# Halving the runs: tiles of U, V and the stored gate matrices in two transfers of 4 KB runs instead of one of 8 KB

## The edit

Every U tile and every V tile is loaded by two `dma_start`s, each with half of what lies in a partition (4 KB). The gate matrices are stored in eight parts instead of four. The counts that the consumers wait for are doubled, since each `dma_start` adds 16. Buffers, the order on the queue and the computation stay.

```diff
+def halves_of(n):
+
+    return slice(0, n // 2), slice(n // 2, n)
...
                 if isinstance(then, UFirst):
                     for t in range(2):
-                        sp.dma_start(then.raw[t][:], then.src[t]).then_inc(then.u_in[t], 16)
+                        for cut in halves_of(KD):
+                            sp.dma_start(then.raw[t][:, cut, :], then.src[t][:, cut, :]).then_inc(then.u_in[t], 16)
...
-    EARLY, PARTS = (B_END - A_END) * EACH, 4
+    EARLY, PARTS = (B_END - A_END) * EACH, 8
...
                 def load_u(t, r, half):
                     sp.wait_ge(u_lo, t - 1)
-                    sp.dma_start(u_raw[r % 2], u_dram[t]).then_inc(u_in[r % 2], 16)
+                    for cut in halves_of(KD):
+                        sp.dma_start(u_raw[r % 2][:, cut, :], u_dram[t][:, cut, :]).then_inc(u_in[r % 2], 16)
...
-                    for part in ((0, 1), (2,), (3,), ())[r % 4] if n >= 0 else ():
+                    for part in ((0, 1, 2, 3), (4, 5), (6, 7), ())[r % 4] if n >= 0 else ():
                         keep_g(n, part)
...
-                    sp.dma_start(v_raw[r][:], v_dram[t]).then_inc(v_in[r], 16)
+                    for e in range(UB):
+                        sp.dma_start(v_raw[r][:, e, :], v_dram[t][:, e, :]).then_inc(v_in[r], 16)
...
-                    split_u(t, t, 16 * (t // 2 + 1))
+                    split_u(t, t, 32 * (t // 2 + 1))
...
-                        low_v(i * 2 + r, r, i * 16 + 16)
+                        low_v(i * 2 + r, r, i * 32 + 32)
...
                     if s in (3, 5):
-                        pool.wait_ge(v_in[s // 4], 32)
+                        pool.wait_ge(v_in[s // 4], 64)
```

More of the change, by code:

```diff
@@ L1580, in _ @@
                                 act.dma_start(keys[h % 2][:], keys_dram[h + 2]).then_inc(keys_in[h % 2], 16)
-                    split_u(t + AHEAD, t + AHEAD, 16 * ((t + AHEAD) // 2 + 1))
+                    split_u(t + AHEAD, t + AHEAD, 32 * ((t + AHEAD) // 2 + 1))
                     for e in range(UB):
@@ L1646, in _ @@
                     if t in (NU - 3, NU - 2):
-                        low_v(t - NU + 3, t - NU + 3, 16)
+                        low_v(t - NU + 3, t - NU + 3, 32)
                 act.wait_ge(dot_ok, NS)
```

## The program it belongs to

```python
def peer_layer(xn, w_pq, sub_keys, expert_u, expert_v):
    ...
    s_top, i_top = lax.top_k(scores, PEER_TOPK)          # 8 heads, 16 of 128 keys on each of two sides
    ...
    best, pos = lax.top_k(cand, PEER_TOPK)               # 16 of the 256 pairs
    idx = jnp.take_along_axis(cand_idx, pos, axis=-1)
    gate = jax.nn.softmax(best, axis=-1).astype(xn.dtype)
    ...
    def expert_block(args):
        xb, ib, gb = args
        u = expert_u[ib]
        h = jax.nn.gelu(jnp.einsum('lkd,ld->lk', u, xb), approximate=False)
        return jnp.einsum('lk,lkd->ld', gb * h, expert_v[ib])
```

## Where the time went without the edit

| | |
|---|---|
| time, median of three runs | 2964.28 us |
| span of the profiled execution | 2959.8 us (timed runs of the kernel: 2959.6, 2966.35, 2964.28) |
| TensorE busy | 2813.8 us (95%) |
| VectorE busy | 1835.2 us (62%) |
| ScalarE busy | 1211.8 us (41%) |
| GpSimd busy | 665.9 us (22%) |
| DMA, whole span | 572.32 MB, mean 193 GB/s |
| SyncE queue q1 | 211,072 packets, 426.30 MB |
| GpSimd queue q0 | 36,864 packets, 134.23 MB |

### Its profile

The page is one execution under the profiler, slowest core; times in us unless marked ns, Lnnn a source line. Parts: engine busy times, 40 slices in busy tenths (PEclk is TensorE's granted clock), DMA queues, the critical chain, the costliest instruction groups (busy, mean ns, idle before and its releaser), DMA issues. The chain is left out here.

```text
span 2959.8 us, 38684 instructions
## 1 busy us (share of the span) xinstructions
PE 2813.8 (95%) x14346; PEld 2409.8 (81%) x14346; DVE 1835.2 (62%) x3324; ACT 1211.8 (41%) x2137; POOL 665.9 (22%) x403
## 2 busy tenths in 40 slices
PE   7999999999999999899999999899988979999998
PEld 5788568799999899898888888788777768888887
DVE  5435643479979888577887888644934554444342
ACT  4433642333338677233333333467434443222222
POOL 0013310024323333455332332044022210000000
PEclk9999999999999999999999999999999999999999
DMA  3211213444457889899999999477365442322232
GB/s 129 85 43 60 66 51 106 156 150 134 134 178 258 306 291 329 329 410 355 367 359 354 362 362 356 168 219 215 126 213 148 133 141 66 114 90 94 99 107 71
DMA packets 251467, 572.32 MB, mean 193 GB/s; under 512 B 43616, under 2 KB 152032, under 8 KB 222272
## 3 DMA queue, kind: packets, MB, share of 16 engines
q1 hardware_dynamic: 211072, 426.30, 42.8%
q0 software_dynamic: 36864, 134.23, 11.6%
q10 hardware_dynamic: 3392, 9.96, 1.0%
HBM read 486.38 MB, written 84.02 MB: 193 GB/s over the span
## 5 line engine op out<-in xcount | busy, mean ns | idle before, releaser
L44 PE MATMUL gla_to_pe_ps<-hh,pe_uh 128*128 128x384 f32 x1024 | 350.3, 342 | 11.4 <-issue 9.6
L46 PE MATMUL gla_to_pe_ps<-hh,pe_ul 128*128 128x384 f32 x1024 | 345.1, 337 | 0.0
L45 PE MATMUL gla_to_pe_ps<-hl,pe_uh 128*128 128x384 f32 x1024 | 344.7, 337 | 0.0
L44 PE MATMUL gla_to_pe_ps<-pe_vh,pe_whi 128*128 128x512 f32 x768 | 299.1, 389 | 4.9 <-DVE pe_vl L1869 4.9
L46 PE MATMUL gla_to_pe_ps<-pe_vh,pe_wlo 128*128 128x512 f32 x768 | 298.8, 389 | 0.0
L45 PE MATMUL gla_to_pe_ps<-pe_vl,pe_whi 128*128 128x512 f32 x768 | 298.8, 389 | 0.0
L1694 POOL DMA_INDIRECT pe_gu<-in_u_rows,pe_urow x128 | 200.2, 1564 | 300.3 <-DVE pe_gu L1830 287.0
L1704 POOL DMA_INDIRECT pe_gv<-in_v_w,pe_vrow x128 | 157.8, 1232 | 329.5 <-DVE pe_acc L1839 304.0
L1830 DVE SCALAR_TENSOR_TENSOR pe_gu<-pe_gu,pe_xs 128x1024 f32<-128x1024 f32 x128 | 155.2, 1220 | 92.9 <-DMA pe_gu<-in_u_rows,pe_urow 92.8
L44 PEld LDWEIGHTS gla_to_pe_ps<-hh,pe_uh 128*128 128x128 f32 x1024 | 194.5, 190 | 13.4 <-issue 13.2
L45 PEld LDWEIGHTS gla_to_pe_ps<-hl,pe_uh 128*128 128x128 f32 x1024 | 194.4, 190 | 0.3
(11 more groups left out here) (607 smaller groups left out, 6853.2 us busy)
## 6 DMA issues: line engine op xcount, KB each, us to landing
pe_first_u<-in_u_w SPq DMA_DIRECT2D x64, 1024.0 KB
pe_v_raw<-in_v_w SPq DMA_DIRECT2D x64, 1024.0 KB
hidden_scratch<-pe_hs SPq DMA_DIRECT2D x64, 384.0 KB
gate_scratch<-pe_stage SPq DMA_DIRECT2D x24, 1024.0 KB, 11.9
pe_hw<-hidden_scratch SPq DMA_DIRECT2D x64, 384.0 KB
pe_gate<-gate_scratch SPq DMA_DIRECT2D x64, 384.0 KB
gf_raw<-in_gdn_w SPq DMA_DIRECT2D x16, 1024.0 KB, 7.3
gb_pk<-pk_scratch SPq DMA_DIRECT2D x64, 256.0 KB, 2.7
```

The source lines that it names most:

```text
L44: pe.matmul(out, lh, rh, start=start, stop=False)
L45: pe.matmul(out, lh, rl, start=False, stop=False)
L46: return pe.matmul(out, ll, rh, start=False, stop=stop)
```

## Expected

The prediction took TensorE to set the pace where the change acts. It summed 2964 us plus 2 for extra packets minus 2 for gathers let in sooner to 2964, no change, and predicted 2963 us, range 2949 to 2981.

## Measured

Change in run time: -0.81%.

The kernel after takes 2938.07 us (median of six runs, 2933.12 to 2944.67) against 2960.09 us for the kernel before in six runs: the ratio is 0.9919, 95% interval 0.9909 to 0.993, so 22 us or 0.8% faster. The profiled execution has a span of 2935.7 us, 24.1 us less than before.

The account below looks back on a forecast made before the run.

Parts of the forecast that it names:

- TensorE sets the pace; its idle time is small and mostly put down to issue, 17.2 us before the one-hot matmuls: V pass: TensorE busy 457.25 of 460 us; U stages: little idle time, 17.2 us in all before the one-hot matmuls.
- Nothing is removed from the end-setting path: Whole kernel: the change moves the same bytes, adds issues on SyncE's queue and takes nothing off the path setting the end.
- Shorter runs let gathers in sooner, worth perhaps 1 to 3 us: Gathers and other small transfers: shorter runs let them in sooner, saving perhaps 1 to 3 us of idle time.
- An extra packet costs 12 ns, which makes 1 to 2 us in the V pass: V pass: eight more packets per engine per tile, 0.1 us of 8.2 us; 6 us if transfers set pace, 1 to 2 counted.
- The DMA engines, already full, can't take more packets, 2980 us: Slower rival, V pass: V tiles come late, TensorE waits 0.2 to 0.3 us a tile, 2980 us; chance of slower 0.27.
- TensorE's 33 us of idle time from 600 to 1860 us shrinks by a third, 2953 us: Faster rival, 600 to 1860 us: TensorE's 33 us idle shrinks by a third, 2953 us; chance of over 0.2% faster 0.25.

## Review

### Why the prediction was wrong

The prediction was no change, 2963 us within 2949 to 2981; measured were 2938 us.

**The main cause.** While it builds the gate matrices (892 to 1195 us before), VectorE does three dot products in each tile with rows of U that GpSimd gathers into a ring of only three buffers. Before the change VectorE waited 38.7 us in that stage for gathers to land, after it 1.4 us; the one-hot rows came late and TensorE with them. The stage ended 24.0 us earlier after the change, and the span is 24.1 us shorter. With the dots reading a tile that needs no gather (their true values left out), and all transfers as before, the kernel took 2937.4 us beside 2957.84 us: the wait for gathers is the cause, and of the full size within the noise (0.9929, 95% interval 0.9912 to 0.9946, against 0.9919 for the change itself). The gathers land sooner because the packets that compete with them are shorter: with the gate stores' runs cut from 8 KB to 4 KB in the same number of transfers of the same size, and nothing else changed, the kernel took 2936.81 us beside 2961.44 us. Doubling the number of stores with 8 KB runs gave 2947.38 us, 14.1 us of those 24.6, so the size or the number of transfers has an influence too, unexplained.

**What the packets show.** The trace's packet records, by queue and size: how long one takes (median), and how many of the 16 engines (the records add up to slightly more) hold a packet of the gathers (queue q0, 4096 B) on the mean, in slices of 0.2 us of the gate stage in which all engines are held by the gathers and one size of the other queue.

```
kernel                    the other queue's packets    gathers hold    equal turns would give
before                    8192 B, 309 ns               5.6 of 16.2     159/(159+309): 5.5
after                     4096 B, 159 ns               7.6 of 16.3     159/(159+159): 8.2
before                    3072 B, 121 ns               9.6 of 16.3     159/(159+121): 9.3
```

The queues get about equal numbers of packets. Equal bytes would have the gathers hold about 8.2, 8.2 and 8.1, which the first and the last row rule out. By equal turns a gather of 128 packets, eight on each engine, needs 8 x (159 + 309) = 3.7 us against 8 KB packets and 8 x 318 = 2.5 us against 4 KB packets, 1.2 us less. That is an estimate, and a rough one: other packets come in between, and some packets take much longer than the median (the mean of the 8192 B packets in the stage was 395 ns before, that of the other queue's 4096 B packets 180 ns after). The packet records also give the landing itself, from GpSimd's issue of a gather to the end of its last packet, with packets assigned to gathers in order of start. The mean over the stage was 8.1 us before the change and 7.5 us after it, 7.6 us with only the stores' runs halved and 7.8 us with only their number doubled. So the gathers landed 0.6 us earlier, half the estimate, and the run with the smaller gain lies between. The stage became shorter by 24 us in 24 tiles, 1.0 us a tile; a tile has three gathers, and only those that land late are waited for, so neither figure gives the other. The Trainium skill says in "DMA: Bandwidth & Descriptors", section "Queues, rings and completion order", that a DMA engine goes around its queues and changes only at packet boundaries, a packet there being a group of descriptors. The shares in the table (5.6 of 16.2 engines against 8 KB) agree with turns of equal numbers; how many descriptors one turn holds they don't tell.

Step by step:

- "TensorE sets the pace; its idle time is small and mostly put down to issue, 17.2 us before the one-hot matmuls." This is the step that failed. That idle time was the shadow of VectorE's wait for gathers, and "issue" only means that the profile named no releaser. The prediction has no word on VectorE's wait for gathered rows: it was 86.8 us from 600 to 1344 us, 38.7 us of it in this stage, where VectorE's work and this wait together fill the time (303.5 of 303.6 us). And it was not small: the same 1880 or so matmuls of the stage took 303.6 us before and 279.6 us after, 24.0 us less, where the busy column showed 17.3 us idle. "Nothing is removed from the end-setting path" fell with it: the wait for gathers was on that path.
- "Shorter runs let gathers in sooner, worth perhaps 1 to 3 us." The mechanism was right, the term was mis-sized: it is 22 to 24 us. The times per byte of the two queues had been compared, but not what a gather meets when it takes turns with the other queue.
- "An extra packet costs 12 ns, which makes 1 to 2 us in the V pass." The price of a packet about holds: 2 x 159 - 309 = 9 ns. The V pass, first to last low part of V, took 521.6 us before and 524.2 us after, and between 521.1 and 525.4 us in the five kernels of the experiments that load each V tile in one transfer. The kernels with V left whole had 2935.19 us (U alone halved) and 2934.35 us (gate stores alone in eight), against 2938.07 us with all three halved, too close to call a cost.
- "The DMA engines, already full, can't take more packets, 2980 us." It didn't happen: the V pass ran at 351 GB/s with TensorE busy for 460 of 460 us.
- "TensorE's 33 us of idle time from 600 to 1860 us shrinks by a third, 2953 us." The right direction, but too small: the gate stage alone gave back its 17.3 us of idle time and 6.7 us more that the busy column counts as work.

Why not more than 22 us: after the change TensorE is busy for the whole of the stage, 279.6 of 279.6 us. The U tiles alone in halves (2935.19 us) and the gate stores alone in eight parts (2934.35 us) each come within about 2 us of that floor in the stage, so the parts of the change don't add up.

### What to carry to other kernels

Where short transfers of one queue are waited for (a gather into a small ring) and another queue streams long runs, look for the wait on the engine that feeds TensorE, stage by stage, even if TensorE's idle time says "issue"; beside the busy column, read how long the same number of matmuls takes, and the weight loads. Shorter runs on the streaming queue, down to the size of the waited packets, cost next to nothing here (9 ns a packet) and gave 0.8%. It was enough to do so on one of the streams that ran beside the gathers, and the gain ends where TensorE's own work begins.

### What the runs showed of the hardware

- Packets of two queues share the DMA engines by number and not by bytes: 4 KB gather packets held 5.6 of 16 engines against 8 KB packets, 7.6 against 4 KB and 9.6 against 3 KB; shares by bytes would be about 8.2, 8.2 and 8.1.
- Transfers of 64 partitions in one block were slow. With every U, V and gate transfer halved at partition 64 the kernel took 3229.51 us; in the V pass 8 KB packets took 575 ns instead of 309 and the full DMA engines moved 252 GB/s instead of 357. With gate stores of every other partition, as small as those, 8 KB packets kept 309 ns. The Trainium skill, "DMA: Bandwidth & Descriptors", section "The descriptor swizzle", has partitions 0 to 63 on the even ports and 64 to 127 on the odd ports. The slow packets would fit half the ports being idle at a time, but no run here measured ports.
- Transfers of 512 KB in 4 KB runs lost no rate that shows: 329 GB/s instead of 297 from 890 to 1195 us, where more was asked for, and 351 from 1400 to 1860 us, the same as in the two kernels that leave V in 1 MB transfers and halve U alone or the gate stores alone (351 each).
